# Key and value projections as seven products of quarters in place of eight, with quarter loads and paired first units

## What was changed

For the keys of tiles 2, 1, 0 and the values of tiles 2 and 1, the token tile (512 x 1024) and the weights (1024 x 512) are each cut into quarters, and the four quarters of the result are formed of seven products of a quarter, or of a sum or difference of quarters (S of tokens, T of weights), in place of eight. Each product is a unit of 48 matmuls of 256 columns. GpSimd forms 8 combinations of weights and 12 of tokens in float32, in place in the raw buffers; each is then split like any operand. ScalarE copies three products of a tile to `kept`; VectorE adds three later ones to them; a later product may also start from what an earlier one left in its bank's group of sums (`STARTS`). The high half of a summed quarter is made by ScalarE, its low half by GpSimd. Loads are quarters of a tile (two half-blocks of 128 x 512), and the first two are loaded in two parts. The first four value units run in pairs, the two of a pair each with half of the contraction in turn. All splits are on ScalarE and VectorE. Keys and values are held for two tiles, not four. Fill pieces, splits and takings are placed by new tables with five points per step.

```diff
+PRODUCTS = [(("x", 0, 0), ("w", 0, 0)), (("x", 0, 1), ("w", 1, 0)), (("S", 2), ("T", 2)), (("S", 1), ("T", 1)),
+            (("S", 3), ("T", 3)), (("S", 4), ("w", 1, 1)), (("x", 1, 1), ("T", 4))]
+NPROD = len(PRODUCTS)
+KEPT = {0: 0, 2: 1, 3: 2}
+ADDED = {1: 0, 4: 2, 5: 1}
+RESULT = {1: (0, 0), 4: (1, 1), 5: (0, 1), 6: (1, 0)}
+STARTS = (0, 1, 3)
+COMBOS = {"S": [(1, (1, 1), (1, 0), "add", (1, 1)), (3, (1, 0), (0, 0), "subtract", (1, 0)),
+                (2, (0, 0), (1, 1), "subtract", (0, 0)), (4, (0, 1), (0, 1), "subtract", (0, 0))],
+          "T": [(3, (1, 1), (1, 1), "subtract", (0, 1)), (1, (0, 1), (0, 1), "subtract", (0, 0)),
+                (2, (0, 0), (1, 1), "add", (0, 0)), (4, (1, 0), (1, 0), "subtract", (0, 0))]}
...
+UNITS_PRE = [("v", 0, TOP, 1), ("v", 1, TOP, 1), ("v", 0, TOP, 0), ("v", 1, TOP, 0), ("q", 0), ("q", 1),
+             ("k", 0, TOP), ("k", 1, TOP), ("k", 2, TOP), ("k", 3, TOP)] + grown("K", 2, range(3))
+PAIRED = (0, 2)
...
+    if kind in "KV":
+        a, b = PRODUCTS[unit[2]]
+        return [(0, parts(operand(a, unit[1])) + parts(operand(b, G_K if kind == "K" else G_V)))]
...
+    -70: [('x', 3, 1, 0, 0), ('w', 6, 0, 0, 0), ('x', 3, 1, 0, 1), ('w', 6, 0, 0, 1), ('w', 6, 0, 1), ('x', 3, 1, 1), ('w', 6, 1, 0), ('w', 6, 1, 1)],
+    -65: [('x', 3, 0, 0)],
+    -60: [('x', 3, 0, 1), ('own', 0), ('own', 1), ('own', 2), ('own', 3)],
+    -45: [('w', 5, 0, 1), ('T', 6, 3), ('T', 6, 1)],
+    -40: [('T', 6, 2), ('T', 6, 4)],
+    -35: [('T', 5, 3), ('T', 5, 1), ('T', 5, 2)],
+    -30: [('x', 2, 1, 1), ('S', 2, 1), ('x', 2, 0, 0), ('S', 2, 3)],
...
+SPLIT_BY_POOL = []
...
+        k_all = sb("k_all", [PART, KV_TILES, 2, PAIRS, TILE], F16)
+        v_all = sb("v_all", [PART, KV_TILES, 2, SUB, ATTN_W], F16)
+        kept = sb("kept", [PART, len(KEPT), BANK], F32)
...
+                _, t, number = unit
+                x_name, w_name = PRODUCTS[number]
+                tokens, columns_of = operands(operand(x_name, t)), operands(operand(w_name, G_K if kind == "K" else G_V))
+                first, second = (columns_of, tokens) if kind == "K" else (tokens, columns_of)
+                starts = number in STARTS
+                for s in range(2):
+                    for c in range(4):
+                        for m, (a, b) in enumerate(three_of(first, second)):
+                            prods.append((slice(s * HW, (s + 1) * HW), a[:, s, c, :], b[:, :, c, :],
+                                          starts and (s, c, m) == (0, 0, 0), (c, m) == (3, 2)))
...
+                if u in PAIRED:
+                    for first in (0, PIECES // 2):
+                        for v in (u, u + 1):
+                            for piece in range(first, first + PIECES // 2):
+                                unit_piece(v, piece)
+                elif u - 1 not in PAIRED:
...
+                if kind in "KV" and unit[2] in KEPT:
+                    if unit[0] == "V" or unit[1] < 2:
+                        former = next(v for v in reversed(POOL_LOWS) if v < u and ADDED[UNITS[v][2]] == KEPT[unit[2]])
+                        act.wait_ge(pool_low_done, pool_low_count(former))
+                    nc.scalar.activation(kept[:, KEPT[unit[2]], :], src[:, :], ACT.Copy, scale=PROJ_SCALE)\
+                        .then_inc(proj_free[bank(u)], 1)
+                    return
...
+            def sum_high(u):
+                unit = UNITS[u]
+                act.wait_ge(proj_free[bank(u)], taken(u))
+                free_tile(unit)
+                place = high_low_place(unit)[0]
+                nc.scalar.activation(place, like(kept[:, ADDED[unit[2]], :], place), ACT.Copy).then_inc(hi_done, 1)
...
+                if unit[0] in "KV" and unit[2] in ADDED:
+                    kept_by = u - 1 if unit[2] in (1, 4) else u - 3
+                    dve.wait_ge(unit_done, u + 1)
+                    dve.wait_ge(proj_free[bank(kept_by)], taken(kept_by))
+                    at = kept[:, ADDED[unit[2]], :]
+                    stt(out=at, in0=src[:, :], scalar=PROJ_SCALE, in1=at, op0=ALU.mult, op1=ALU.add)\
+                        .then_inc(proj_free[bank(u)], 1)
+                elif unit[0] in "qkvKV":
...
+            def combine(item):
+                number, _, a, op, b = next(combo for combo in COMBOS[item[0]] if combo[0] == item[2])
+                name = "x" if item[0] == "S" else "w"
+                before = COMBINED.index(item)
+                former = (name, *raw_of(item)[1:])
+                for place in {a, b, raw_of(item)[2:4]}:
+                    pool.wait_ge(*landed(LOAD[parts((name, item[1], *place))[-1]]))
+                if former in ITEM or former in PARTED:
+                    pool.wait_ge(split_done, splits_before(parts(former)))
+                if before:
+                    pool.wait_ge(combined, before)
+                nc.gpsimd.tensor_tensor(place_of(parts(raw_of(item))[-1]), place_of(parts((name, item[1], *a))[-1]),
+                                        place_of(parts((name, item[1], *b))[-1]), OPS[op]).then_inc(combined, 1)
+            def sum_low(u):
+                unit = UNITS[u]
+                pool.wait_ge(hi_done, hi_count(u))
+                hi, lo = high_low_place(unit)
+                nc.gpsimd.tensor_tensor(lo, like(kept[:, ADDED[unit[2]], :], lo), hi, ALU.subtract)\
+                    .then_inc(pool_low_done, 1)
```

More of the change, by code:

```diff
@@ L134 @@
[L134 to L158, removed]
@@ new lines, with grown @@
+TOP = NKT - 1
+def grown(kind, t, products=range(NPROD)):
+    return [(kind, t, m) for m in products]
+UNITS_PRE = [("v", 0, TOP, 1), ("v", 1, TOP, 1), ("v", 0, TOP, 0), ("v", 1, TOP, 0), ("q", 0), ("q", 1),
+             ("k", 0, TOP), ("k", 1, TOP), ("k", 2, TOP), ("k", 3, TOP)] + grown("K", 2, range(3))
+SCORES_AHEAD_OF = len(UNITS_PRE) - 2
+PAIRED = (0, 2)
+BLOCKS = [('K', 2),
+          ('V', 2),
+          ('K', 1),
+          ('V', 1),
+          ('K', 0),
+          ('v', 0, 0, 1),
+          ('za', 0),
+          ('v', 0, 0, 0),
+          ('bz', 1),
+          ('bz', 0),
+          ('bz', 2),
+          ('za', 1),
+          ('bz', 3),
+          ('c', 0),
+          ('h', 0),
+          ('c', 1),
+          ('h', 1),
+          ('v', 1, 0, 1),
+          ('c', 2),
+          ('h', 2),
+          ('c', 3),
+          ('h', 3),
+          ('v', 1, 0, 0),
+          ('o', 0),
+          ('o', 1)]
@@ L182 @@
+FILL = [unit for block in BLOCKS for unit in (grown(*block, [m for m in range(NPROD) if (*block, m) not in UNITS_PRE])
+                                              if block[0] in "KV" else [block])]
+UNITS = UNITS_PRE + FILL
+NPRE, NU = len(UNITS_PRE), len(UNITS)
+EARLY_PARTS = [list(range(CHUNKS, CHUNKS + HP)), [0], [1], [2], [3]]
 EARLY_CHUNKS = [c for part in EARLY_PARTS for c in part]
@@ L186, with columns @@
 LAST_CHUNKS = list(range(CHUNKS + HP, 2 * CHUNKS))
[L187 to L197, removed]
+def columns(unit):
+    kind = unit[0]
+    return {"K": DCH // 2 * 3 * 2 * HW, "V": DCH // 2 * 3 * 2 * HW, "c": DCH * 3 * OWN_H, "h": DCH * 3 * OWN_H,
+            "o": len(EARLY_CHUNKS) * 3 * BANK}.get(kind, DCH * 3 * BANK)
@@ new lines, in fill_halves, with point, after_unit @@
+def fill_halves():
+    pieces = iter([(u, k) for u in range(NPRE, NU) for k in range(PIECES)])
+    return [[next(pieces) for _ in range(count)] for count in HALF_PIECES]
+FILLS = fill_halves()
+POINTS = 5
+def point(n, k):
+    return POINTS * n + k
+def after_unit(u):
+    return POINTS * (u - NPRE)
+BEGIN = {u: after_unit(u) - 1 for u in range(NPRE)}
+END = {u: after_unit(u) for u in range(NPRE)}
+HALF_OF_END = {}
+EARLY_POINTS = 2
+for _h, _pieces in enumerate(FILLS):
+    _first, _count = (0, EARLY_POINTS) if _h % 2 == 0 else (EARLY_POINTS, POINTS - EARLY_POINTS)
+    _total, _done = sum(columns(UNITS[u]) for u, _ in _pieces), 0
+    for _u, _k in _pieces:
+        if _k == 0:
+            BEGIN[_u] = point(_h // 2, _first + _count * _done // _total)
+        _done += columns(UNITS[_u])
+        if _k == PIECES - 1:
+            END[_u] = max(point(_h // 2, _first + min(_count - 1, _count * _done // _total)) + LATER.get(UNITS[_u], 0),
+                          END[_u - 1])
+            HALF_OF_END[_u] = _h
@@ new lines, in summed_at @@
+def summed_at(tick):
+    return [u for u in range(NU) if UNITS[u][0] in "KV" and UNITS[u][-1] in ADDED
+            and END[u] + (POINTS if END[u] < 0 else 1) == tick]
+TICKS = [after_unit(u) for u in range(-1, NPRE)] + [point(n, k) for n in range(NS) for k in range(POINTS)]
+HI_ORDER = [u for tick in TICKS for u in
+            [v for v in taken_at(tick) if UNITS[v][0] in "qkv" or (UNITS[v][0] in "KV" and UNITS[v][-1] == NPROD - 1)]
+            + summed_at(tick)]
+POOL_LOWS = [u for tick in TICKS for u in summed_at(tick)]
@@ L206, in needs_of @@
     if kind == "k":
         _, pair, t = unit
-        return [(0, w_loads(G_K, pair) + [load for s in reversed(range(SUB)) for load in x_loads(t * SUB + s)])]
```

(136 more changed lines are left out.)

526 lines of the change are left out of this document (296 added, 230 removed), and 57 rows, old and new, of tables (FILL, SPLITS, X_PLACES).

## The computation

```python
proj = einsum('bsd,de->bse', x, w_in)            # x 2048 x 1024, w_in 1024 x 4096, float32
b_c, c_c, h_c, z_c, q, k, v, z_a = split(proj, 8)
conv_out = silu(z_c) * short_conv(b_c, c_c, h_c, conv_w)
# attention, 8 heads of 64: z = q.k/8;  log_w = log_sigmoid(z) - sum of softplus(z) over later visible keys
attn_out = silu(z_a) * (exp(log_w) @ v)          # strictly causal
out = layer_norm(alpha * x + concat(conv_out, attn_out) @ w_out)
```

## The kernel as it stood

| what | value |
|---|---|
| device time, median of 3 executions | 334.48 us (334.47 to 334.96) |
| span of the profiled execution, slowest core | 333.6 us (cores: 331.1 to 333.6) |
| TensorE matmuls busy | 315.5 us, 95%, 2,878 matmuls |
| VectorE busy | 218.0 us, 65% |
| ScalarE busy | 184.7 us, 55% |
| GpSimd busy | 54.2 us, 16% |
| read from HBM per core | 32.68 MB |

### One profiled run, no edit

How to read it: one execution, slowest core, us unless ns; L and a number is a source line. 1 busy time by engine, 2 the same in 40 slices (tenths; PEclk the granted TensorE clock), 3 DMA queues, 4 the chain that set the end, 5 groups by cost and what they waited for, 6 DMA issues and landing times.

```text
span 333.6 us, 6739 instructions; the slowest of 8 cores (331.1 to 333.6 us)
## 1 busy us (share of the span) xinstructions
PE 315.5 (95%) x2878; PEld 211.3 (63%) x2878; DVE 218.0 (65%) x337; ACT 184.7 (55%) x252; POOL 54.2 (16%) x50
## 2 busy tenths in 40 slices
PE   6399999999999999999999999999999998999991
PEld 2188645854488857688885587557866475774440
DVE  3465465656743584563476597568879999787066
ACT  3445264446644565556648648955776657765221
POOL 3100000000011101012101101221522132333202
PEclk9589999999999999999999999999999999999997
DMA  5999930053450121112321532111033512000003
GB/s 144 297 304 330 314 144 0 2 172 110 168 186 2 63 67 63 63 44 85 128 83 46 190 103 103 49 65 63 2 128 126 192 64 66 2 1 2 0 2 126
DMA packets 11839, 34.17 MB, mean 102 GB/s; under 512 B 1568, under 2 KB 3104, under 8 KB 11808
## 3 DMA queue, kind: packets, MB, share of 16 engines
q1 hardware_dynamic: 11808, 33.73, 31.1%
HBM read 32.68 MB, written 1.05 MB: 101 GB/s over the span
## 4 chain that ended last, share of the span: by engine, by line
PE 75%; DVE 15%; ACT 3%; DMA 3%; issue 2%; SPq 1%; POOL 0%; DVEq 0%; ACTq 0%
PE proj L700 61%; DVE w_lo L999 4%; PE arg L748 4%; PE arg L726 3%; PE o_acc L777 3%; DMA raw<-in_w_blocks_dram 3%; DVE sp L1067 2%; PE arg L814 2%; PE sums L742 1%; DVE sp L1038 1%; ACT wt_hi L916 1%; DVE sp_lo L1044 1%; SPq L598 1%; ACT w_hi L843 1%; DVE stats L1186 1%
## 5 line engine op out<-in xcount | busy, mean ns | idle before, releaser
L1246 POOL TENSOR_TENSOR wt_lo<-wt,wt_hi 128x640 f16<-128x640 f32 (+11 forms) x24 | 41.4, 1726 | 230.8 <-ACT wt_hi L916 230.8
L700 PE MATMUL proj<-w_hi,xt_hi 128*128 128x256 f16 x256 | 70.9, 277 | 7.4 <-DVE w_lo L999 7.4
L700 PE MATMUL proj<-w_hi,xt_lo 128*128 128x256 f16 x256 | 70.8, 277 | 0.0
L700 PE MATMUL proj<-w_lo,xt_hi 128*128 128x256 f16 x256 | 70.8, 277 | 0.0
L700 PE MATMUL proj<-xo_hi,w_hi 128*128 128x256 f16 (+1 forms) x192 | 53.3, 277 | 0.0
L700 PE MATMUL proj<-xo_lo,w_hi 128*128 128x256 f16 (+1 forms) x192 | 53.2, 277 | 0.0
L700 PE MATMUL proj<-xo_hi,w_lo 128*128 128x256 f16 (+1 forms) x192 | 53.2, 277 | 0.0
L700 PE MATMUL proj<-xt_hi,w_hi 128*128 128x512 f16 x128 | 48.6, 380 | 0.5 <-ACT u_conv L863 0.5
L700 PE MATMUL proj<-xt_lo,w_hi 128*128 128x512 f16 x128 | 48.5, 379 | 0.0
L700 PE MATMUL proj<-xt_hi,w_lo 128*128 128x512 f16 x128 | 48.5, 379 | 0.0
L999 DVE SCALAR_TENSOR_TENSOR w_lo<-raw,w_hi 128x1024 f16<-128x1024 f32 (+2 forms) x31 | 37.6, 1241 | 5.2 <-POOL w_hi L1256 3.6
(11 more groups left out here) (118 smaller groups left out, 506.7 us busy)
## 6 DMA issues: line engine op xcount, KB each, us to landing
raw<-in_w_blocks_dram SPq DMA_DIRECT2D x20, 512.0 KB, 4.5
raw<-in_x_blocks_dram SPq DMA_DIRECT2D x8, 512.0 KB, 5.7
raw<-in_w_out_dram SPq DMA_DIRECT2D x8, 512.0 KB, 4.0
v_all<-in_x_blocks_dram SPq DMA_DIRECT2D x4, 512.0 KB, 9.2
k_all<-in_w_blocks_dram SPq DMA_DIRECT2D x4, 512.0 KB, 12.6
v_all<-in_w_blocks_dram SPq DMA_DIRECT2D x4, 512.0 KB, 13.2
raw<-in_x_own_dram SPq DMA_DIRECT2D x4, 288.0 KB, 13.6
k_all<-in_x_blocks_dram SPq DMA_DIRECT2D x2, 512.0 KB, 11.2
```

Of the source, the lines that this page charges most:

```text
L700: last = mm(proj[bank(u)][:, cols], lhs, rhs, start=start, stop=stop, skip_group_check=True)
L1246: nc.gpsimd.tensor_tensor(seen(wt_lo[:, n % 2, :], n), seen(wt[:, :], n), seen(wt_hi[:, n % 2, :], n), ALU.subtract).then_inc(wtl_done, 1)
```

## On the chip

Change in run time: +3.4%.

The changed kernel takes 345.77 us (345.61 to 347.29, 4 executions) against 334.56 us for the kernel before, 3.4% slower: ratio 1.0345, 95% interval 1.0322 to 1.0369. The products were saved, and more than they bring was lost elsewhere.

What follows compares the result with a forecast made beforehand. The prediction took TensorE's stream of matmuls to bound the kernel where the change acts. From 334.5 us it took 12.9 us for saved matmuls and 1.5 us for pairing, added 3 us of waits: 323 us, 80% range 318.5 to 329.5.

Steps and rivals of the forecast that it cites:

- The saving, 12.9 us on a stream bound by TensorE: Five tile projections: one product in eight removed, 30,720 matmul columns or 60 matmuls of 512 columns, saves 12.9 us.
- 3 us for new waits: First combinations (operands loaded, split, combined, split again) and the attention steps: new waits were put at 3 us.
- VectorE gets perhaps 25 us, 245 in all: VectorE over the whole kernel: perhaps 25 us of added work, making it busy 245 of 322 us.
- some 29, and 60 to 80: Added work: ScalarE about 19 us for splits plus some 10 us for copies and high halves; GpSimd 60 to 80 us.
- The averages leave room: Whole kernel: average busy times were said to leave room for the added work, VectorE at 245 of 322 us.
- From 250 to 300 us VectorE is already busy for 45.6 of 50 us: Late steps: VectorE already busy 45.56 of 50 us, and filler taken from the steps leaves less cover for the softplus chain.
- 1.5 us won at the start by pairing: Load-bound start: pairing the first units wins 1.5 us of the 7.4 us that first matmuls wait for a split.
- The way to a slower kernel: most steps wait, 337 us: Combinations ahead of weights' low half, VectorE and ScalarE late: most of 24 steps wait 0.7 us or more; slower, chance 0.07.

## Looking back

### Why the prediction was wrong

Forecast were 323 us, a range of 318.5 to 329.5, and 91% for faster. It became 345.8 us. **The main cause: the work that feeds and surrounds the seven products, done by VectorE, ScalarE and GpSimd, costs TensorE more waiting than the saved matmuls are worth.** By the traces 12.8 us of matmul work are saved and 22.9 us are lost. Ahead of the attention 7.9 us are lost because GpSimd's combinations come late and, by their reads of SBUF, stretch VectorE's splits; in the last seven steps 9.1 us are lost to the 16 splits placed last. With the 20 combinations on GpSimd and the 16 latest splits shrunk to 8 columns, and all matmuls kept, the same kernel took 329.4 us, 1.65% less than the kernel before, and its median core 326.2 us in place of 342.8.

- *The saving, 12.9 us on a stream bound by TensorE.* Right: the matmul work fell by 12.8 us, the 256-column matmuls cost no more per column, and in the sixteen steps from the first on the time followed the work (178.0 to 155.8 us, for 24.4 us less work).
- *3 us for new waits.* This is the step that failed. It was 22.9 us, 19.5 of them in two places that the averages hide.
- *VectorE gets perhaps 25 us, 245 in all* (218 and 25 are 243). It got 49.9, 267.9 in all. The added splits were sized rightly: 19 at 1.22 us are 23 us, and with combinations of 8 columns VectorE was busy for 244.5 us in all. ScalarE and GpSimd too got about what was forecast, 25.0 and 75.5 us (some 29, and 60 to 80). What was missing is that VectorE is slowed by GpSimd. A split of 1,024 columns with both inputs in SBUF takes 1.22 us alone and 2.2 to 2.4 on average when GpSimd overlaps more than half of it. With combinations of 8 columns, VectorE's busy time in the stretch ahead of the attention fell from 64.0 to 49.3 us, and that stretch from 83.7 to 75.8. The Trainium skill, page "SBUF — State Buffer", section "Who interferes with whom", says that a VectorE instruction with two SBUF inputs contends with a GpSimd instruction that reads SBUF, and not with one that only writes it. The runs agree: 32 us of GpSimd at work, mostly memsets, left VectorE at 49.0 us in that stretch; reading operations for which no other engine waited brought it to 58.3.
- *The averages leave room.* They did not where it counts. Ahead of the attention VectorE went from 40.0 busy us of 72.9 to 64.0 of 83.7, and it works in its order: the bank that TensorE needed was freed only behind three splits, two of them stretched (6.9 us for 3.7). The combinations also delay their own splits, and that alone, made with memsets ahead of combinations of 8 columns, cost 2.5 us; with the reads of the full combinations it was 7.9 us, so the reads cost 5.4 us, the clock fall that follows the wait included.
- *From 250 to 300 us VectorE is already busy for 45.6 of 50 us.* This was seen and priced only within those 3 us. The new tables put the splits of 16 operands into the 16th to 24th step, and VectorE does 16 splits in the last seven steps where it did 5. There TensorE waits 10.0 us in all for the softplus and the weights, which VectorE and ScalarE work out between their splits. These steps took 75.0 us for 66.3 us of matmuls, against 56.0 us for 58.2 before. With VectorE's 16 low halves cut to 8 columns they took 69.3 us, and with ScalarE's high halves cut too 65.9 us.
- *1.5 us won at the start by pairing.* Not seen: even with combinations of 8 columns the first stretch is 3.2 us longer than before, for 2.5 us more work. No run separates the pairing from the other loads.
- *The way to a slower kernel: most steps wait, 337 us.* The direction was right, and its mechanism was half right. VectorE and ScalarE do run late by their splits, but where it cost much was the last seven steps. That most of the 24 steps would wait did not come about: on core 0 TensorE waited for 1.8 us in all from 84 to 240 us. It hardly waited for the low half of the weights on GpSimd (0.4 us in the whole span); ScalarE did so twice, 3.4 us in a stretch that lost little and 2.0 us in the last steps; and the sixteen steps in which GpSimd was busiest lost 2.2 us in all. The larger part of the combinations' harm was to VectorE, ahead of the attention, which that sentence did not have.

Open: 0.7 us of the stretch ahead of the attention, 1.1 us of the sixteen steps behind it, 1.8 us of the last seven and 1.3 us of the end were not run down. The other 1.1 us of the sixteen steps came back with combinations of 8 columns. That better tables could place the splits without loss was not tried. The kernels with operations cut to 8 columns leave work out, so they show what a mending could bring at most and are not one.

### What to carry to other kernels

A trick that saves matmuls is paid in vector work: forming combinations, splitting them, adding results. Price that work at the stretch where it falls and at the pace it has beside the other engines, not by its mean alone and the busy share of the whole span. Moving elementwise work to an idle GpSimd is not free if it reads SBUF while VectorE works on two SBUF inputs; look in the trace for one instruction with two durations. When a kernel is filled by tables, cut before and after at the same marks and compare length with matmul work in each stretch: here that gave both places of the loss from two traces.

### What the runs showed of the hardware

- GpSimd's float32 add of 1,024 columns in SBUF takes 2.35 us alone and 3.11 us beside VectorE's splits. The split, 1.22 us, takes up to 3.4 us then: the one of 3.36 us ended 1.1 us behind the GpSimd operation beside it, as if it had waited for that one and then run at its own pace. Two GpSimd operations of half the length let it in between, and ahead of the attention it took up to 2.1 us.
- VectorE instructions with one input in PSUM and one in SBUF (`k_all<-proj,k_all`, `kept<-proj,kept`) keep 0.68 to 0.69 us whether GpSimd works or not.
- GpSimd memsets of 512 float32 columns take 0.52 us and slow no split: those that memsets alone overlapped for more than half took 1.23 us at most.
- After a wait of TensorE of 3.8 to 4.8 us near 70 us, the granted clock was at 1.2 GHz for 3.4 or 6.8 us on all eight cores. The changed kernel's matmuls of 256 columns start 0.213 us apart in it, and 0.109 us at full clock. With combinations of 8 columns neither that wait nor that clock fall was there.
- The price of a clock fall of 3.4 us is read from the cores of one execution. With combinations of 8 columns six cores had one at the start of the last stretch, behind the attention's last sums, and took 29.1 to 29.5 us for it; the two without took 27.8.
